# Shared residual transposes, a merged first load and a rearranged end in a hybrid SSD, attention and PEER block

## The chip, the cores and the metric

The kernel runs on one core of a Trainium2 chip as one program with explicit semaphores. TensorE (PE) multiplies, VectorE (DVE) and ScalarE (ACT) work on SBUF and PSUM, GpSimd (POOL) works on SBUF and issues gathers and scatters, SyncE (SP) issues most transfers. The metric is the device time of one execution in microseconds, as the median of three runs. A lower time is better.

## The reference

One layer over 256 tokens of width 2048, fp32 throughout:

- `xn = rmsnorm(x)`, then one input projection whose columns go to two head groups: a Mamba-2 scan (16 heads of 64, causal convolution, chunks of 64, gated group norm) and a sliding-window attention with sinks (16 query heads, 2 key heads). Both outputs go through one output projection: `h = x + concat(y_ssd, y_att) @ w_out`.
- PEER: `q = rmsnorm(h) @ wq`; per token and each of 8 heads the 16 best of 128 x 128 product keys give 16 expert numbers and softmax gates; expert e contributes `gate * gelu(u[e] . xn) * v[e]`. The tables `u` and `v` have 16384 rows of 2048 each. `h = h + sum of the contributions`.
- The output is `rmsnorm(h) * norm_f_g`.

## The kernel before, in words

**Layout.** In the first part all activations lie transposed: feature on the partition, 256 tokens (T) on the free axis, 16 tiles of 128 features. `x_sb` and `h_sb` are such arrays, 128 x 4096; `h_sb` is the residual after the output projection. At the end tokens lie on the partitions. The 256 tokens are split in three: tokens 0 to 63 (the narrow rows, `B_TOK`), 64 to 191 (the wide rows, `A_TOK`; together 192, `DENSE`), and 192 to 255 (the sparse rows, `SPARSE` = 64).

**fp32 out of parts.** A matmul's fp32 operand is cut into a high and a low part: ScalarE copies a piece of 128 x 1024 into `high`, VectorE subtracts it from the raw piece into `low` (L1039, L1046). SP loads the pieces into a ring of slots, and each load waits until VectorE is done with the slot.

**Stages.** (1) Start: eleven warm-up products on zeros (`WARM`, L2061), while SP loads x in five parts (`X_PARTS`) among the halves of the first two weight chunks (L482 to L490). ScalarE multiplies each tile of x with its gain (`gain_x`, L694), VectorE makes the low part (`low_x`, L1082), and TensorE begins with the first quarter of each chunk (`first_quarter`, L2075 to L2077). (2) Projection, scan, attention, output projection. (3) Query: for each of 16 chunks of `wq` a product, a `query_step` on ScalarE and one on VectorE, and the scores. Behind the first three chunks TensorE transposes the sparse tokens of `h_sb` (16 transposes, L2329) into rows 0 to 63 of PSUM banks 4 to 7. ScalarE copies these rows to `acc_s[0:64]` (L913), and VectorE sets the other 64 rows of `acc_s` to zero (L1593); `acc_s` later sums the experts of the sparse tokens, in two halves. SP saves the 192 dense columns of `h_sb` to `h_scratch` in HBM (L520), since its place is used again. (4) The u table, 128 chunks; VectorE does the routing beside it. (5) The v table, 128 chunks: TensorE adds each chunk's contribution for the narrow rows (`narrow_rows`, banks 4 to 7, L2360 and L2362) and the wide rows (`wide_rows`, banks 0 to 3, L2371). The narrow rows' weights stand beside a low part of 64 columns, so rows 0 to 63 of banks 4 to 7 collect the high products and rows 64 to 127 the low ones. The very first products of the narrow rows start the banks afresh. Sparse tokens are done by gathers (GpSimd) and `sparse_unit` (VectorE, L1800). Early in this stage SP loads the saved residual back into `h_back` (L568), and after 16 chunks TensorE adds it by 32 transposes (`add_h`, L2408): 16 of 64 tokens into the narrow banks, 16 of 128 tokens into the wide banks.

**The end.** When the narrow banks are complete, ScalarE copies their low rows out (L1002) and VectorE adds them to rows 0 to 63 (L1841). The final norm of the narrow rows: ScalarE squares and sums (L1010), VectorE forms the variance, ScalarE the square root (L1015), VectorE the inverse with a correction step (`last_inverse`, L1865 to L1870). The left half of the columns is multiplied with the gains by VectorE (`gained`, L1848) and scaled by GpSimd (L656), the right half in one VectorE instruction (`scaled`, L1880) after the inverse. The wide rows go the same way behind them: left half with the gains by VectorE (`gained_bank`, L1876) and scaled by ScalarE (L1025), right half by `scaled`. SP's queue stores the narrow right half, the narrow left half and the wide right half, in this order (L575); ScalarE's queue stores the wide left half (L1027).

**Order.** Each engine runs its own list, written out by hand. `own` on VectorE counts its own steps for the waits on itself. `taken`, `used`, `lo_done` and the like are semaphores that pass buffers on.

Of the kernel before, what the change touches and what calls it, by code (L numbers as in the profile page):

```python
# [14 lines left out]
F32 = mybir.dt.float32  # L15
F32R = mybir.dt.float32r
U32 = mybir.dt.uint32
ALU = mybir.AluOpType
# [4 lines left out]
P = 128  # L23
# [24 lines left out]
DT_WIDE = P // DT_GROUPS  # L48
X_PARTS = ((0, 2), (2, 4), (4, 8), (8, 12), (12, 16))
BC_TILES = 2 * GROUPS  # L50
# [13 lines left out]
ZERO_CHUNKS = 4  # L64
WARM = 11
PIECE = 1024
# [52 lines left out]
def build(nc, x_t, small, id_iota, w_in, w_out, w_q, keys, u_tab, v_tab, g_f, out):  # L119
    h_scratch = nc.dram_tensor("h_scratch", (P, KT * DENSE), F32).ap()  # L120
    cs_scratch = nc.dram_tensor("cs_scratch", (1, SSD_HEADS * BLK), F32).ap()
# [6 lines left out]
    with ExitStack() as ctx:  # L128
        def sb(stack, name, cols, dt=F32):
            return stack.enter_context(nc.sbuf_tensor(name, [P, cols], dt))  # L130
# [21 lines left out]
        w_odd = sb(ctx, "w_odd", 2 * DENSE + SPARSE, F32R)  # L152
        h_back = sb(ctx, "h_back", KT * DENSE)
        g_last = sb(ctx, "g_last", D)
        raw_more = sb(ctx, "raw_more", 2 * PIECE)
        sb(ctx, "unused", 2 * KT * T - 2 * DENSE - SPARSE - KT * DENSE - D - 2 * PIECE)
        with ExitStack() as inputs:
# [150 lines left out]
        consts_in = sem("consts_in")  # L308
        x_in = [sem(f"x_in{k}") for k in range(5)]
        keys_in = sem("keys_in")  # L310
# [16 lines left out]
        tile_lo = sem("tile_lo")  # L327
        h_summed = sem("h_summed")
        h_squared = sem("h_squared")
        x_summed = sem("x_summed")  # L330
        dve_own = sem("dve_own")
# [123 lines left out]
        def _(sp):  # L455
# [26 lines left out]
            load_x(0)  # L482
            load_x(1)
            load_half(0, 0, w_in[W_BC])
            load_half(1, 0, w_in[W_BC + 1])
            load_x(2)
            load_x(3)
            load_half(0, 1, w_in[W_BC])
            load_half(1, 1, w_in[W_BC + 1])
            load_x(4)  # L490
            sp.wait_ge(first_lo, 2)
# [27 lines left out]
            by_tile = lambda t, n: t.rearrange("p (k t) -> p k t", t=n)  # L519
            sp.dma_start(by_tile(h_scratch, DENSE), by_tile(h_sb, T)[:, :, 0:DENSE]).then_inc(h_saved, 16)  # L520

# [40 lines left out]
            for e in range(3, N_KEYS):  # L562
                load_rows(2 * e)
                load_rows(2 * e + 1)
                if e - 3 < H_PARTS:
                    n = KT * DENSE // H_PARTS
# [94 lines left out]
        def _(act):  # L661
# [43 lines left out]
            act.wait_ge(x_in[0], 32)  # L705
            gain_x(0)
            gain_x(1)
            act.wait_ge(x_in[1], 16)
            gain_x(2)
            gain_x(3)  # L710
            cut_quarter(0, 0)
            cut_quarter(0, 1)
            cut_quarter(1, 0)
            act.wait_ge(x_in[2], 16)
            for kk in range(4, 8):
                gain_x(kk)
            cut_quarter(1, 1)
            act.wait_ge(x_in[3], 16)
            gain_x(8)
# [5 lines left out]
            cut_quarter(0, 3)  # L725
            act.wait_ge(x_in[4], 16)
            for kk in range(12, 16):
# [182 lines left out]
            for m in range(4):  # L910
                query_step(m, m % 2)
            act.wait_ge(h_turned, 1)
            nc.scalar.activation(acc_s[0:SPARSE].rearrange("p (b n) -> p b n", b=4), ps[0:SPARSE, 4:8, :],  # L913
                                 ACT.Copy).then_inc(h_tok_ok, 1)
# [107 lines left out]
            square_sums(4, 1, 1, all_rows, a_sq, a_col)  # L1022
            last_sqrt(1, all_rows, a_col)
            act.wait_ge(a_inverse, 1)
            nc.scalar.activation(a_out[0], a_sq[0], ACT.Copy, scale=a_col[:, 7:8]).then_inc(a_left_ok, 1)  # L1025
# [5 lines left out]
        def _(dve):  # L1031
# [97 lines left out]
            own.settle()  # L1129
            V.tensor_tensor(sq_sb[:, 0:T], sq_sb[:, 0:T], sq_sb[:, T:2 * T], ALU.add).then_inc(x_summed, 1)  # L1130
            dve.wait_ge(small_in, 48)
# [382 lines left out]
            def out_low(m):  # L1514

                a, b = m * T, (m + 1) * T
                if m < KT - 1:
                    add_square(m, m % 2)
                else:
                    dve.wait_ge(h_squared, KT)  # L1520
                    own.settle()
                    V.tensor_tensor(h_sum, h_sum, h_sq[m % 2], ALU.add).then_inc(h_summed, 1)
# [68 lines left out]
            for m in range(2):  # L1591
                query_step(m, m)
            own.step(V.memset(acc_s[SPARSE:], 0.0))  # L1593
            with dve.Fori(1, KT // 2 - 1) as i:
                own.enter(i - 1, 2)
                for j in range(2):
                    query_step(2 * i + j, j)
            own.leave(KT // 2 - 2)
            for m in range(KT - 2, KT):
                query_step(m, m % 2)  # L1600
# [276 lines left out]

            def scaled(n, rows, dst, col):

                return V.scalar_tensor_tensor(out=by_bank(dst[1][rows]), in0=ps[rows, 6 - 4 * n:8 - 4 * n, :],  # L1880
                                              scalar=col[rows, 7:8], in1=by_bank(g_part(1, rows)),
                                              op0=ALU.mult, op1=ALU.mult)

            first_var(0, half_s, b_col)
            own.step(gained(0, 0, half_s, b_sq))
            second_var(0, half_s, b_col)
            dve.wait_ge(last_root, 1)
            last_inverse(half_s, b_col, b_inverse)
            scaled(0, half_s, b_out, b_col).then_inc(b_right_ok, 1)
            first_var(1, all_rows, a_col)  # L1890
# [4 lines left out]
            last_inverse(all_rows, a_col, a_inverse)  # L1895
            scaled(1, all_rows, a_out, a_col).then_inc(a_right_ok, 1)


        @block.tensor
        def _(pe):  # L1900
# [99 lines left out]
            def sum_x():  # L2000
                pe.wait_ge(small_in, 48)
                pe.wait_ge(x_summed, 1)
                sum_tiles(7, 0, [0], sq_sb).then_inc(summed, 1)
# [303 lines left out]
            def sum_h():  # L2307
                pe.wait_ge(h_summed, 1)
                sum_tiles(7, 0, [0], h_sum).then_inc(summed, 1)
# [43 lines left out]

            def narrow_rows(par, hf, start=False, stop=False):

                vh, vl = table_piece(par, hf)
                w = w_t[par]
                acc = [ps[:, 4 + 2 * hf + n, :] for n in range(2)]
                for n in range(2):
                    mm(acc[n], w[:, DENSE:DENSE + 2 * SPARSE], vh[n], start=start, stop=False, skip_group_check=True)  # L2360
# [20 lines left out]
            def expert_rows(e, par, start=False):  # L2381
# [22 lines left out]

            def add_h(rows, bank, at):

                for k in range(KT):
                    mm(ps[0:rows, bank + k // 4, (k % 4) * P:(k % 4 + 1) * P], h_back[:, k * DENSE + at:k * DENSE + at + rows],  # L2408
                       ident, start=False, stop=False, is_transpose=True, skip_group_check=True)
# [98 lines left out]
```

## Time and profile before

| | us |
|---|---|
| median of three runs | 1710.43 (1710.02 to 1710.83) |
| profiled execution | 1711.51 |
| its span, first to last instruction | 1709.6 |

| engine | busy us | share of the span |
|---|---|---|
| PE (matmul) | 1696.2 | 99% |
| DVE | 1338.0 | 78% |
| ACT | 926.8 | 54% |
| POOL | 533.3 | 31% |

The profiled execution's time contains some 1.9 us around the span. Busy shares are means over all stages. Matmuls are pipelined, so a matmul's duration overlaps the next one's; what a matmul costs is the distance from one start to the next. A row's "idle before" names the engine, tile and line whose signal ended the idle time.

### The profile page before, as it was taken

What the parts mean: (1) busy time and instruction counts of PE and PEld (TensorE: products, weight loads), DVE (VectorE), ACT (ScalarE), POOL (GpSimd) and SP (SyncE); (2) the same over time, 40 slices, a digit from 0 to 9 for tenths busy, and PEclk for the clock granted to TensorE, in tenths of its full rate; (3) what the DMA queues carried; (4) which work ended last, traced back from release to release, by engine and by line L of the source; (5) the groups of instructions that cost most, each with busy time, mean ns of one, the idle gap of its engine ahead of it and who ended that gap; (6) DMA issues with size and microseconds to landing.
All of it is one profiled execution on the core that took longest, in us unless ns stands there. A gap on an engine that the chain in (4) does not pass through costs nothing.

```text
span 1709.6 us, 26967 instructions
## 1 busy us (share of the span) xinstructions
PE 1696.2 (99%) x9721; PEld 1484.8 (87%) x9721; DVE 1338.0 (78%) x2127; ACT 926.8 (54%) x1591; POOL 533.3 (31%) x337
## 2 busy tenths in 40 slices
PE   9999999999999999999999999999999999999997
PEld 8999998988888888888888888888888888888886
DVE  7888889878999998555555666668878888888887
ACT  7546756544555554554454454455555555555556
POOL 0000000000017887777773000057555412122110
PEclk9999999999999999999999999999999999999999
DMA  7654568786667888778787888899999999999995
GB/s 274 216 204 161 187 199 275 228 243 211 204 199 194 195 197 191 194 198 197 194 194 220 258 265 264 271 363 344 370 333 364 354 366 365 359 366 361 362 333 156
DMA packets 186545, 445.74 MB, mean 261 GB/s; under 512 B 59360, under 2 KB 94448, under 8 KB 177776
## 3 DMA queue, kind: packets, MB, share of 16 engines
q1 hardware_dynamic: 146688, 372.94, 64.9%
q0 software_dynamic: 39504, 71.55, 15.7%
q8 instruction: 23, 0.38, 0.1%
q10 hardware_dynamic: 288, 0.53, 0.1%
q14 instruction: 42, 0.34, 0.1%
HBM read 423.79 MB, written 20.57 MB: 260 GB/s over the span
## 4 chain that ended last, share of the span: by engine, by line
PE 96%; DVE 2%; DMA 1%; ACT 1%; issue 0%; SPq 0%; DVEq 0%; ACTq 0%
PE ps L1928 23%; PE ps L2371 20%; PE ps L1934 12%; PE ps L1914 8%; PE ps L2360 7%; PE ps L2362 7%; PE ps L1912 4%; PE ps L2264 2%; PE ps L1986 2%; PE ps L1987 2%; PE ps L1988 2%; PE ps L2180 1%; DMA raw<-w_in 1%; PE ps L2267 1%; PE ps L2181 1%; PE ps L2182 1%
## 5 line engine op out<-in xcount | busy, mean ns | idle before, releaser
L1039 DVE TENSOR_TENSOR low<-raw,high 128x1024 fp32r<-128x1024 f32 x376 | 457.9, 1222 | 73.2 <-ACT high L674 63.0
L674 ACT ACTIVATE high<-raw 128x1024 fp32r<-128x1024 f32 x376 | 393.2, 1052 | 53.6 <-PE ps L1988 22.9
L1928 PE MATMUL ps<-acts,high 128*128 128x512 f32 x1472 | 350.5, 390 | 0.0
L1928 PEld LDWEIGHTS ps<-acts,high 128*128 128x128 f32 x1472 | 272.6, 188 | 54.2
L667 ACT ACTIVATE high<-raw 128x1024 fp32r<-128x1024 f32 x172 | 182.3, 1061 | 166.1 <-PE ps L2371 162.5
L625 POOL DMA_INDIRECT big<-v_tab,half_sb x64 | 107.5, 1680 | 488.8 <-DVE big L1800 296.6
L1046 DVE TENSOR_TENSOR low<-raw,high 128x1024 fp32r<-128x1024 f32 x172 | 206.3, 1222 | 59.4 <-ACT high L667 58.9
L605 POOL DMA_INDIRECT gate_scratch<-gates_sb,cells_sb x128 | 213.7, 1670 | 66.2 <-issue 66.2
L933 ACT ACTIVATE side<-ps 128x256 f32<-128x256 f32 x128 | 49.1, 384 | 317.4 <-PE ps L1934 214.2
L1934 PEld LDWEIGHTS ps<-acts,low 128*128 128x128 f32 x1472 | 188.7, 191 | 7.2
L1934 PE MATMUL ps<-acts,low 128*128 128x256 f32 x1472 | 190.9, 283 | 0.0
L1628 DVE TENSOR_TENSOR side<-ps,side 128x256 f32<-128x256 f32 x128 | 53.9, 421 | 136.6 <-ACT side L933 136.6
L2371 PE MATMUL ps<-high,w_odd 128*128 128x512 f32 x512 | 157.5, 389 | 0.0
L2371 PE MATMUL ps<-high,w_even 128*128 128x512 f32 x512 | 157.3, 389 | 0.0
L1800 DVE SCALAR_TENSOR_TENSOR big<-big,share_sb 128x2048 f32<-128x2048 f32 x64 | 150.2, 2347 | 0.3
L612 POOL DMA_DIRECT2D half_sb<-swap_sb x4 | 4.5, 1128 | 427.2 <-DVE swap_sb L1724 427.2
L1914 PE MATMUL ps<-acts,high 128*128 128x512 f32 x576 | 137.4, 391 | 0.0
L667 ACT ACTIVATE high<-raw_more 128x1024 fp32r<-128x1024 f32 x84 | 89.2, 1061 | 83.8 <-PE ps L2371 82.4
L1046 DVE TENSOR_TENSOR low<-raw_more,high 128x1024 fp32r<-128x1024 f32 x84 | 101.0, 1223 | 31.3 <-ACT high L667 31.2
L1914 PEld LDWEIGHTS ps<-acts,high 128*128 128x128 f32 x576 | 105.9, 188 | 20.5
L2371 PEld LDWEIGHTS ps<-high,w_even 128*128 128x128 f32 x512 | 96.1, 188 | 20.0
L2371 PEld LDWEIGHTS ps<-high,w_odd 128*128 128x128 f32 x512 | 96.1, 188 | 20.0
(306 smaller groups left out, 3055.7 us busy)
## 6 DMA issues: line engine op xcount, KB each, us to landing
raw<-u_tab SPq DMA_DIRECT2D x256, 512.0 KB, 4.3
raw<-v_tab SPq DMA_DIRECT2D x172, 512.0 KB, 7.4
raw_more<-v_tab SPq DMA_DIRECT2D x84, 512.0 KB, 7.8
raw<-w_in SPq DMA_DIRECT2D x60, 512.0 KB, 4.0
raw<-w_out SPq DMA_DIRECT2D x32, 512.0 KB, 5.2
raw<-w_q SPq DMA_DIRECT2D x32, 512.0 KB, 5.0
gate_scratch<-side SPq DMA_DIRECT2D x32, 384.0 KB, 5.7
big<-gate_scratch SPq DMA_DIRECT2D x16, 768.0 KB, 7.5
```

Of the source, the lines that this page charges most:

```text
L605: nc.gpsimd.indirect_dma_start(out=gate_cells, out_offset=bass.IndirectOffsetOnAxis(ap=ix, axis=0), in_=v, in_offset=None, compute_op=ALU. ...
L667: nc.scalar.activation(slot(high, s), v_raw[q % V_RING], ACT.Copy).then_inc(hi_done, 1)
L674: nc.scalar.activation(slot(high, s), slot(raw, s), ACT.Copy).then_inc(hi_done, 1)
L1039: V.tensor_tensor(slot(low, s), slot(raw, s), slot(high, s).bitcast(F32), ALU.subtract).then_inc(lo_done, 1)
L1046: V.tensor_tensor(slot(low, s), v_raw[q % V_RING], slot(high, s).bitcast(F32), ALU.subtract).then_inc(lo_done, 1)
L1800: V.scalar_tensor_tensor(out=acc_s, in0=row_in[n % ROWS], scalar=share_sb[:, n:n + 1], in1=acc_s, op0=ALU.mult, op1=ALU.add).then_inc(row_ ...
L1914: ins = mm(ps[:, par, :], tile_of(high, kk), both_tiles(kk), start=False, stop=(kk == KT - 1), skip_group_check=True)
L1928: mm(both, tile_of(high, kk), both_of(kk), start=(kk == 0), stop=False, skip_group_check=True)
L1934: ins = mm(acc, tile_of(low, kk), hi_of(kk), start=False, stop=(kk == KT - 1), skip_group_check=True)
L2360: mm(acc[n], w[:, DENSE:DENSE + 2 * SPARSE], vh[n], start=start, stop=False, skip_group_check=True)
L2362: ins = mm(acc[n], w[:, DENSE:DENSE + 2 * SPARSE], vl[n], start=False, stop=stop, skip_group_check=True)
L2371: ins = mm(ps[:, 2 * hf + n, :], wt, v[n], start=start and k == 0, stop=stop and k == 2, skip_group_check=True)
```

## The change: what it does

**Residual.** VectorE no longer clears half of `acc_s` behind `query_step(1)`. In the same place it writes for each of the 16 tiles 128 columns into `acc_s`: the difference of the narrow and the sparse tokens (`tensor_tensor`) and the sparse tokens (`tensor_copy`), and signals `h_fed`. TensorE waits for it and makes 16 transposes of 128 columns: rows 0 to 63 of banks 4 to 7 then hold narrow minus sparse, rows 64 to 127 sparse. ScalarE copies the sparse rows from there to `acc_s[64:128]`, and VectorE clears `acc_s[0:64]` in front of the last two query steps. The banks stay as they are; the first narrow products of stage 5 add to them. When the low rows are added to the high ones at the end, the sparse part cancels and the narrow residual is left. So `add_h` keeps only its 16 transposes for the wide tokens, and only 128 columns a tile are saved and loaded back.

**Start.** x's first four tiles come in one transfer, and x's second part is issued behind the first two weight halves as before. One warm-up product fewer. Two semaphores are merged into `squares_summed`.

**End.** VectorE multiplies the narrow right half with the gains (`gained(0, 1, ...)`) in front of its wait for the square root. ScalarE scales it, behind its last square root and in front of the wide left half.

```
-X_PARTS = ((0, 2), (2, 4), (4, 8), (8, 12), (12, 16))
+X_PARTS = ((0, 4), (4, 8), (8, 12), (12, 16))
-WARM = 11
+WARM = 10
-    h_scratch = nc.dram_tensor("h_scratch", (P, KT * DENSE), F32).ap()
+    h_scratch = nc.dram_tensor("h_scratch", (P, KT * P), F32).ap()
...
             load_x(0)
-            load_x(1)
             load_half(0, 0, w_in[W_BC])
             load_half(1, 0, w_in[W_BC + 1])
+            load_x(1)
             load_x(2)
-            load_x(3)
             load_half(0, 1, w_in[W_BC])
             load_half(1, 1, w_in[W_BC + 1])
-            load_x(4)
+            load_x(3)
...
-            sp.dma_start(by_tile(h_scratch, DENSE), by_tile(h_sb, T)[:, :, 0:DENSE]).then_inc(h_saved, 16)
+            sp.dma_start(by_tile(h_scratch, P), by_tile(h_sb, T)[:, :, SPARSE:DENSE]).then_inc(h_saved, 16)
...
             act.wait_ge(x_in[0], 32)
-            gain_x(0)
-            gain_x(1)
-            act.wait_ge(x_in[1], 16)
-            gain_x(2)
-            gain_x(3)
+            for kk in range(4):
+                gain_x(kk)
...
             act.wait_ge(h_turned, 1)
-            nc.scalar.activation(acc_s[0:SPARSE].rearrange("p (b n) -> p b n", b=4), ps[0:SPARSE, 4:8, :],
+            nc.scalar.activation(acc_s[SPARSE:].rearrange("p (b n) -> p b n", b=4), ps[SPARSE:, 4:8, :],
                                  ACT.Copy).then_inc(h_tok_ok, 1)
...
             last_sqrt(1, all_rows, a_col)
+            act.wait_ge(b_inverse, 1)
+            nc.scalar.activation(b_out[1][half_rows], b_sq[1][half_rows], ACT.Copy,
+                                 scale=b_col[half_rows, 7:8]).then_inc(b_right_ok, 1)
             act.wait_ge(a_inverse, 1)
...
             for m in range(2):
                 query_step(m, m)
-            own.step(V.memset(acc_s[SPARSE:], 0.0))
+            turned_in = acc_s.rearrange("p (k t) -> p k t", t=P)
+            h_tiles = h_sb.rearrange("p (k t) -> p k t", t=T)
+            own.step(V.tensor_tensor(turned_in[:, :, 0:SPARSE], h_tiles[:, :, 0:SPARSE], h_tiles[:, :, DENSE:], ALU.subtract))
+            V.tensor_copy(turned_in[:, :, SPARSE:], h_tiles[:, :, DENSE:]).then_inc(h_fed, 1)
...
             own.leave(KT // 2 - 2)
+            dve.wait_ge(h_turned, 1)
+            own.step(V.memset(acc_s[0:SPARSE], 0.0))
...
             second_var(0, half_s, b_col)
+            own.step(gained(0, 1, half_s, b_sq))
             dve.wait_ge(last_root, 1)
             last_inverse(half_s, b_col, b_inverse)
-            scaled(0, half_s, b_out, b_col).then_inc(b_right_ok, 1)
             first_var(1, all_rows, a_col)
...
             pe.wait_ge(var_ok, 2)
+            pe.wait_ge(h_fed, 1)
             for k in range(KT):
-                ins = nc.tensor.transpose(ps[0:SPARSE, 4 + k // 4, k % 4 * P:(k % 4 + 1) * P],
-                                          h_sb[:, k * T + DENSE:(k + 1) * T], ident)
+                ins = mm(ps[:, 4 + k // 4, k % 4 * P:(k % 4 + 1) * P], acc_s[:, k * P:(k + 1) * P], ident,
+                         start=(k % 4 == 0), stop=False, is_transpose=True, skip_group_check=True)
             ins.then_inc(h_turned, 1)
...
                         pe.wait_ge(lo_done, 2 * c + hf + 1)
-                        narrow_rows(par, hf, start=True)
+                        narrow_rows(par, hf)
...
             pe.wait_ge(h_in, 16 * H_PARTS)
-            add_h(SPARSE, 4, 0)
-            add_h(P, 0, SPARSE)
+            for k in range(KT):
+                mm(ps[:, k // 4, (k % 4) * P:(k % 4 + 1) * P], h_back[:, k * P:(k + 1) * P],
+                   ident, start=False, stop=False, is_transpose=True, skip_group_check=True)
```

## Rows read from the trace of the kernel before

**Rows 1.** The page, part 4: the chain that ended last, by engine.

```profile
PE 96%; DVE 2%; DMA 1%; ACT 1%; issue 0%; SPq 0%; DVEq 0%; ACTq 0%
```

**Rows 2.** Waits of TensorE, longest: us in total, times, longest us.

```profile
PE ps L2075 <- DVE low L1091: 2.0, 2, 1.3
```

**Rows 3.** Windows: busy us of each engine, granted clock, DMA share, GB/s; v stage.

```profile
1140.00:1200.00 60.00, 60.00 (x266) 49.68 (x265) 48.20 (x47) 33.77 (x55) 45.10 (x26) 1.00 0.96 351
```

**Rows 4.** Waits of ScalarE between 1100 and 1700 us, same columns as Rows 2.

```profile
ACT high L667 <- PE ps L2371: 245.0, 242, 4.3
...
ACT high L667 <- DMA raw<-v_tab: 3.6, 4, 1.8
```

**Rows 5.** Timeline of TensorE around `add_h`: start us, us, instruction, count.

```profile
1261.67 3.66 PE L2408 MATMUL ps<-consts,h_back 128*64 128x128 f32 x32
1265.08 0.70 PE L2360 MATMUL ps<-high,w_even 128*128 128x512 f32 x2
```

**Rows 6.** Timeline of TensorE in the query stage.

```profile
324.17 1.91 PE L2329 MATMUL ps<-consts,big 128*64 128x128 f32 x16
325.84 3.89 PE L1928 MATMUL ps<-b_all,high 128*128 128x512 f32 x16
```

**Rows 7.** Timeline of VectorE in the query stage, idle time before in brackets.

```profile
323.52 0.42 DVE L1506 TENSOR_TENSOR acts<-big,acts 128x256 fp32r<-128x256 f32 x1
324.43 1.76 DVE L1593 MEMSET big<- 64x2048 f32 x1 [0.48 <-issue]
...
399.38 0.42 DVE L1578 TENSOR_TENSOR big<-ps,big 128x256 f32<-128x256 f32 x1 [2.92 <-ACT big L904]
```

**Rows 8.** VectorE's groups by form: busy us, mean ns of one, idle before.

```profile
L1039 DVE TENSOR_TENSOR low<-raw,high 128x1024 fp32r<-128x1024 f32 x376 | 457.9, 1222 | 73.2 <-ACT high L674 63.0
...
L1279 DVE TENSOR_SCALAR big<-big 128x256 f32<-128x256 f32 x16 | 5.6, 349 | 0.1
L1279 DVE TENSOR_SCALAR big<-big 128x128 f32<-128x128 f32 x16 | 4.5, 281 | 0.0
```

**Rows 9.** Timeline of ScalarE at the start.

```profile
8.76 0.63 ACT L699 ACTIVATE high<-raw 128x512 fp32r<-128x512 f32 x1 [1.16 <-DMA raw<-w_in]
10.04 1.71 ACT L694 ACTIVATE acts<-big,side 128x256 fp32r<-128x256 f32 x4 [0.65 <-DMA big<-x_t]
```

**Rows 10.** Windows of the start, TensorE alone: busy, clock, DMA share, GB/s.

```profile
2.00:3.00 1.00, 1.00 (x5) 1.00 0.88 239
...
4.00:5.00 1.00, 1.00 (x7) 1.00 1.01 317
```

**Rows 11.** Timeline of VectorE in the tail.

```profile
1698.05 1.21 DVE L1848 TENSOR_TENSOR big<-ps,g_last 64x1024 f32<-64x1024 f32 x1
...
1699.84 0.15 DVE L1865 RECIPROCAL big<-big 64x1 f32<-64x1 f32 x1 [0.27 <-ACT big L1015]
...
1700.47 1.28 DVE L1880 SCALAR_TENSOR_TENSOR big<-ps,big,g_last 64x1024 f32<-64x1024 f32 x1
```

**Rows 12.** Timeline of ScalarE in the tail.

```profile
1702.76 0.20 ACT L1015 ACTIVATE big<-big 128x1 f32<-128x1 f32 x1 [0.95 <-DVE big L1860]
1703.88 1.15 ACT L1025 ACTIVATE big<-big 128x1024 f32<-128x1024 f32 x1 [0.92 <-DVE big L1870]
```

**Rows 13.** Timeline of GpSimd in the tail.

```profile
1700.54 2.85 POOL L656 TENSOR_SCALAR big<-big 64x1024 f32<-64x1024 f32 x1 [9.27 <-DVE big L1870]
```

**Rows 14.** Windows of the tail, columns as in Rows 3.

```profile
1700.70:1702.80 2.10, 0.00 (x0) 0.00 (x0) 1.99 (x5) 1.15 (x5) 2.10 (x1) 1.00 0.00 0
1702.80:1704.20 1.40, 0.00 (x0) 0.00 (x0) 1.29 (x5) 0.48 (x2) 0.58 (x1) 0.98 0.85 187
1704.40:1705.70 1.30, 0.00 (x0) 0.00 (x0) 0.76 (x1) 0.63 (x1) 0.00 (x0) 0.50 0.91 202
1706.20:1708.20 2.00, 0.00 (x0) 0.00 (x0) 0.00 (x0) 0.00 (x0) 0.00 (x0) 0.50 1.01 401
1708.20:1709.00 0.80, 0.00 (x0) 0.00 (x0) 0.00 (x0) 0.00 (x0) 0.00 (x0) 0.50 0.41 159
```

More of the change, by code:

```diff
@@ L152, in build @@
         w_odd = sb(ctx, "w_odd", 2 * DENSE + SPARSE, F32R)
-        h_back = sb(ctx, "h_back", KT * DENSE)
+        h_back = sb(ctx, "h_back", KT * P)
         g_last = sb(ctx, "g_last", D)
         raw_more = sb(ctx, "raw_more", 2 * PIECE)
-        sb(ctx, "unused", 2 * KT * T - 2 * DENSE - SPARSE - KT * DENSE - D - 2 * PIECE)
+        sb(ctx, "unused", 2 * KT * T - 2 * DENSE - SPARSE - KT * P - D - 2 * PIECE)
         with ExitStack() as inputs:
@@ L308, in build @@
         consts_in = sem("consts_in")
-        x_in = [sem(f"x_in{k}") for k in range(5)]
+        x_in = [sem(f"x_in{k}") for k in range(len(X_PARTS))]
         keys_in = sem("keys_in")
@@ L327, in build @@
         tile_lo = sem("tile_lo")
-        h_summed = sem("h_summed")
+        h_fed = sem("h_fed")
         h_squared = sem("h_squared")
-        x_summed = sem("x_summed")
+        squares_summed = sem("squares_summed")
         dve_own = sem("dve_own")
@@ L565, in _ @@
                 if e - 3 < H_PARTS:
-                    n = KT * DENSE // H_PARTS
+                    n = KT * P // H_PARTS
                     a, b = (e - 3) * n, (e - 2) * n
@@ L713, in _ @@
             cut_quarter(1, 0)
-            act.wait_ge(x_in[2], 16)
+            act.wait_ge(x_in[1], 16)
             for kk in range(4, 8):
@@ L717, in _ @@
             cut_quarter(1, 1)
-            act.wait_ge(x_in[3], 16)
+            act.wait_ge(x_in[2], 16)
             gain_x(8)
@@ L725, in _ @@
             cut_quarter(0, 3)
-            act.wait_ge(x_in[4], 16)
+            act.wait_ge(x_in[3], 16)
             for kk in range(12, 16):
@@ L1129, in _ @@
             own.settle()
-            V.tensor_tensor(sq_sb[:, 0:T], sq_sb[:, 0:T], sq_sb[:, T:2 * T], ALU.add).then_inc(x_summed, 1)
+            V.tensor_tensor(sq_sb[:, 0:T], sq_sb[:, 0:T], sq_sb[:, T:2 * T], ALU.add).then_inc(squares_summed, 1)
             dve.wait_ge(small_in, 48)
@@ L1521, in out_low @@
                     own.settle()
-                    V.tensor_tensor(h_sum, h_sum, h_sq[m % 2], ALU.add).then_inc(h_summed, 1)
+                    V.tensor_tensor(h_sum, h_sum, h_sq[m % 2], ALU.add).then_inc(squares_summed, 1)
                 dve.wait_ge(tile_hi, m + 1)
@@ L1876, in gained_bank @@
                 return V.tensor_tensor(a_sq[0][:, n * w:(n + 1) * w], ps[:, n, :], g_last[:, n * w:(n + 1) * w], ALU.mult)
[L1878 to L1882, printed above, removed]
             first_var(0, half_s, b_col)
@@ L1895, in _ @@
             last_inverse(all_rows, a_col, a_inverse)
-            scaled(1, all_rows, a_out, a_col).then_inc(a_right_ok, 1)
+            V.scalar_tensor_tensor(out=by_bank(a_out[1]), in0=ps[:, 2:4, :], scalar=a_col[:, 7:8],
+                                   in1=by_bank(g_part(1, all_rows)), op0=ALU.mult, op1=ALU.mult).then_inc(a_right_ok, 1)
         @block.tensor
@@ L2001, in sum_x @@
                 pe.wait_ge(small_in, 48)
-                pe.wait_ge(x_summed, 1)
+                pe.wait_ge(squares_summed, 1)
                 sum_tiles(7, 0, [0], sq_sb).then_inc(summed, 1)
@@ L2307, in sum_h @@
             def sum_h():
-                pe.wait_ge(h_summed, 1)
+                pe.wait_ge(squares_summed, 2)
                 sum_tiles(7, 0, [0], h_sum).then_inc(summed, 1)
@@ L2352, in table_piece, with narrow_rows @@
                 return [[t[:, s * PIECE + n * 512:s * PIECE + (n + 1) * 512] for n in range(2)] for t in (high, low)]
-            def narrow_rows(par, hf, start=False, stop=False):
+            def narrow_rows(par, hf, stop=False):
                 vh, vl = table_piece(par, hf)
@@ L2359, in narrow_rows @@
                 for n in range(2):
-                    mm(acc[n], w[:, DENSE:DENSE + 2 * SPARSE], vh[n], start=start, stop=False, skip_group_check=True)
+                    mm(acc[n], w[:, DENSE:DENSE + 2 * SPARSE], vh[n], start=False, stop=False, skip_group_check=True)
                 for n in range(2):
@@ L2403, in expert_pairs @@
                         expert_rows(2 * i + j, (C_V_TAB + j) % 2)
[L2405 to L2409, printed above, removed]
             expert_pairs(1, N_KEYS // 8)
             pe.wait_ge(h_in, 16 * H_PARTS)
-            add_h(SPARSE, 4, 0)
-            add_h(P, 0, SPARSE)
+            for k in range(KT):
+                mm(ps[:, k // 4, (k % 4) * P:(k % 4 + 1) * P], h_back[:, k * P:(k + 1) * P],
+                   ident, start=False, stop=False, is_transpose=True, skip_group_check=True)
             expert_pairs(N_KEYS // 8, N_KEYS // 2 - 1)
```

## The prediction

> **What bounds the kernel now.** I read the chain of waits first: 96% of it is TensorE [rows 1], so an edit on another engine counts only where TensorE has to wait for it, and every matmul taken out or wait put in counts in full. The list of TensorE's waits, read second, has five entries, and the two that matter are both for the low parts of the first weight pieces, 2.0 us together [rows 2]; behind them hardly a gap is left up to the last matmul. The windows come third, for the stage in which the kernel passes over the v table and which holds the transposes that go: TensorE is busy 60.00 us of 60, the DMA engines 96% [rows 3]. Two things could bound that, so the waits of ScalarE, which cuts the arriving pieces, decide: 245.0 us in 242 waits for TensorE to free a buffer, 3.6 us in 4 for a transfer into `raw` [rows 4] (one more, of 1.4 us, is for `raw_more`). The transfers keep up, TensorE sets the pace, and there a removed matmul is worth its time. Behind the last matmul comes a tail in which VectorE, ScalarE, GpSimd and the stores share the end. So I look at four places: the start, the query stage at 324 us, the v stage at 1262 us, the tail.
>
> **V stage: 16 transposes go.** The group of 32 transposes runs from 1261.67 to 1265.08 us, 3.41 us, with no gap on either side [rows 5]. Half go: **-1.70 us**. In the stage that [rows 3, 4] show nothing takes their place at once, since ScalarE is the one that waits. The smaller copy of the residual (1.0 MB out and back instead of 1.5 MB) moves beside TensorE-bound work: 0.
>
> **Query stage: a new wait.** Before, TensorE reads `h_sb`, which has long been written, and does 16 transposes from 324.17 to 325.84 us without a wait [rows 6]. After, it first needs `h_fed`, that is two VectorE instructions over 1024 columns which are issued only behind `query_step(1)`. Behind TensorE's wait stands all its remaining work. VectorE's last instruction of that step ends at 323.52 + 0.42 = 323.94 us; what stood in this place, the memset, started at 324.43 us after a gap for which the trace names nothing [rows 7]. So the subtraction starts between 323.94 and 324.43 us. It takes 1.22 us, as a two-input instruction of 128x1024 does [rows 8]. No fp32 copy from SBUF of this size is in the trace. Its bounds are the nearest rows: with one input, 128 more columns cost 0.349 - 0.281 = 0.068 us, which gives 0.349 + 6 x 0.068 = 0.76 us; at the pace of two inputs it is 1.22 us [rows 8]. The copy has one input, so I take 0.76. Start in the middle, 324.19 + 1.22 + 0.76 = 326.17 us, against 324.17: a wait of **+2.0 us**, with ends of 1.6 (early start, the two overlapping by 0.1) and 2.7 (324.43 + 2.44 - 324.17). The transposes now have 128 columns of weights each; at the mixed group's mean of 3.41/32 = 0.107 us against 1.67/16 = 0.104 they cost 16 x 0.003 = **+0.05 us**. The products behind want nothing later from VectorE: the memset of 1.76 us [rows 7] leaves this place, and two instructions of 1.98 us come. It goes behind the loop, in front of step 14, where VectorE sat idle for 2.92 us in front of its first instruction [rows 7]; its wait for `h_turned` was over 70 us earlier: 0. ScalarE's copy changes its rows and not its size: 0.
>
> **Start.** What TensorE waits for last is the first piece of the second weight chunk: ScalarE gets it at 8.76 us after 1.16 us of idleness, and x's second quarter at 10.04 us after 0.65 us [rows 9]. Both lie behind x's first quarter on the same queue. While x moved as two transfers of 2 KB a row, the engines gave 239 GB/s at a share of 0.88; with the weight pieces, 4 KB a row, 317 GB/s [rows 10]. One transfer of 512 KB then takes 1.65 instead of 2.2 us: up to 0.55 us earlier for all that is behind it, since the order of bytes is nearly kept. If the 239 came from starting and not from row size, it is 0. A loss needs x's first two tiles, which now land with the third and fourth, to hold up the first product by more than the second wait hides; TensorE's two gaps of 2.0 us [rows 2] leave room. I take **-0.4 us** (0 to -0.55), which the TensorE-bound work behind keeps. The warm-up loses one of eleven products, in front of the longer of those two gaps: 0.
>
> **The tail.** VectorE sat idle for 0.27 us before the first reciprocal of the narrow rows [rows 11]. The right half's product with the gains (1.21 us, as the left half's) fills this idleness and pushes the reciprocal by 0.94 us; the 1.28 us of the old combined instruction go [rows 11]. All that follows on VectorE is 1.28 - 0.94 = 0.34 us earlier, with it the wide rows' inverse and right half. ScalarE gets one instruction more: its last square root ends at 1702.76 + 0.20 - 0.34 = 1702.62 us, the narrow right half takes 1.15 us, as the nearest one with a scale [rows 12], and the wide left half starts at 1703.77 instead of 1703.88: only 0.1 us earlier. GpSimd's left half starts 0.9 us later and ends at 1700.54 + 0.9 + 2.85 = 1704.3 us [rows 13]. On SP's queue the narrow right half goes first: before, it was ready at 1700.47 + 1.28 = 1701.75 us [rows 11], now at 1703.8; then come the narrow left half at 1704.3 and the wide right half 0.3 us earlier than before.
>
> If only issue times counted, the tail would gain 0.1 to 0.35 us. But stores from 64 rows ran at 202 GB/s with the engines 91% busy, stores from 128 rows at 401 [rows 14]: while a narrow half moves, the engines are not idle, and half of the rate is gone. Before, the first narrow store was over before the wide ones started (window 1702.8 to 1704.2). After, four stores want the lower 64 rows in one stretch: 262 KB of each narrow half, and 262 KB (half) of each wide one, 1.05 MB at 202 GB/s, 5.2 us. The first data moved about 1.1 us behind that readiness (nothing up to 1702.8, then a busy window [rows 14]), so from 1704.9 us this ends at 1710.1. Before, the last window gave 159 GB/s over 0.8 us, 127 KB, which at 401 GB/s are 0.3 us: data moved until about 1708.5. Against that the step is 1.6 us; counted alike for before (786 KB from 1704.4 us, end at 1708.3) it is 1.75. Bounds: -0.35 and +1.75. I take **+1.2 us**, nearer to the upper, since the 202 is a rate at which all engines were busy.
>
> The Trainium skill, page "SBUF — State Buffer", section "Door 1: The DMA port swizzle (why [64,N] ≈ [32,N])", speaks against this edit: partitions 0 to 63 reach only eight of sixteen DMA ports, so the narrow stores and the lower halves of the wide ones share eight. By that rule the step is at the upper end, the whole sum 0.5 us higher; without it the stores would share the 401 GB/s, and the end would be rival A. The trace agrees so far as 202 against 401 goes; that two kinds of stores share the limit no run here shows yet.
>
> **Sum.** -1.70 + 2.0 + 0.05 - 0.4 + 1.2 = +1.15 us. The profiled execution took 1711.51 us (span 1709.6, 1.9 around it), 1.1 above the median; its sum is 1712.7, and on the median of 1710.43 it gives **1711.6 us**. All low ends: 1.6 + 0.05 - 1.70 - 0.55 - 0.35 = -0.95, 1709.5; all high ends: 2.7 + 0.05 - 1.70 + 0 + 1.75 = +2.8, 1713.2.
>
> **Rivals.** *A, the stores don't collide:* they are short, engines might interleave them at 401 GB/s, and the tail ends 0.2 us earlier. For it: narrow stores were never seen beside others, their 202 could be that of a lone small transfer. Against it: the busy share of 0.91. Sum -0.25: 1710.2 us, and with an early `h_fed` 1709.8. *B, the v stage doesn't give the 1.70 back:* the engines' 96% [rows 3] would make TensorE wait for the next piece; [rows 4] speak against it. Sum +2.85: 1713.3 us. *C, slower:* the clock falls in the new wait at 324 us. In the tail the granted clock is still 0.98 between 1702.8 and 1704.2 us, after TensorE had done nothing since 1700.7 at the latest, and 0.50 (1.2 GHz) from 1704.4 [rows 14]. So 3.5 us of silence pass here without a fall; the wait is 2.0, and only two VectorE instructions at twice their price go beyond what these rows cover. Then the wait is 1.6 us longer, the transposes at half the clock cost 1.7 more, and as much again of the product behind them may: 1.15 + 1.6 + 1.7 = +4.45 or more, 1714.9 us. That the shared transposes save nothing is no rival but the forecast itself: 16 go where TensorE was busy, and it waits for 2 us where it wasn't waiting.
>
> **How the numbers follow.** Of this kernel a measurement can tell about 0.2%, 3.4 us, from no change. Forecast 0.62, A 0.26, B 0.06, C 0.04, and 0.02 for something faster that I don't see: no sum of the low ends reaches -3.4. The forecast, A and B lie inside the 3.4 us: same 0.94, slower 0.04 (C), faster 0.02. The range runs from all low ends to just over all high ends and B, 1709.4 to 1713.4 us.
>
> **What would show it.** In the profile after: a wait of TensorE for VectorE's `big` of about 2.0 us near 324 us (under 1.0 refutes the step); the transposes by `h_back` 16, over in 1.7 us; ScalarE's cut of the second chunk's first piece some 0.4 us earlier than 8.76 us; the first reciprocal of the tail later and the last one earlier; the narrow right store issued near 1703.8 us less what the front gained, and the last landing more than 0.5 us later against the last matmul than before. The forecast is wrong if `h_fed` is there before TensorE wants it (then -0.9 us in all), if the last store lands earlier against the last matmul, or if TensorE shows new waits after 1262 us.

## The result and the profile after

The changed kernel takes 1712.33 us, median of 22 runs (1711.92 to 1714.24), against 1709.84 for the kernel before in 22 runs beside it (1709.35 to 1711.09): +2.49 us, ratio 1.0015 with an interval of 1.0009 to 1.0020. That is inside the 0.2% called no change and inside the range; it is more than the +1.15 of the sum, and two of the four terms missed.

The two profiled executions stand only 0.45 us apart (1711.51 before, 1711.96 after, spans 1709.6 and 1710.2), since one of them had bad luck: in that of before a transfer of `w_in` took 12.51 us at 80 us into the span, and TensorE waited twice for what it feeds. The first line is from the chain of waits of before (start, duration), the others from TensorE's waits of before (total, times, longest).

```profile
80.15 12.51 DMA raw<-w_in
...
PE ps L1986 <- DVE big L1156: 0.5, 1, 0.5
PE ps L1986 <- DVE low L1039: 0.5, 1, 0.5
```

Such waits come and go from one execution to the next: the profiles of two of the experiments have the same pair, a third has 0.5 and 0.2 us, and that of the kernel before with only a new end has neither. So I compare stage by stage, from marks on either side of each, and never the whole spans.

**Waits of TensorE after**, all that are listed, columns as above:

```profile
PE ps L2329 <- DVE big L1595: 1.5, 1, 1.5
PE ps L2060 <- DVE side L1078: 1.1, 1, 1.1
PE ps L2074 <- DVE low L1090: 1.1, 1, 1.1
PE ps L2155 <- DVE big L1361: 0.2, 1, 0.2
```

The first is the new wait for `h_fed`. The 2.0 us in two waits of [rows 2] are now one of 1.1. That looks like a gain of 0.9 at the start and is none: the list counts only waiting, and here the first product itself began later (8.70 us, before 7.86), so that the second chunk's wait fell away.

**The query stage after**, timeline of TensorE (start, us, idle before in brackets), then of VectorE; in front of them TensorE's scores before the change:

```profile
323.73 0.60 PE L2320 MATMUL ps<-big 128*128 128x128 f32 x4
```

```profile
322.51 0.60 PE L2319 MATMUL ps<-big 128*128 128x128 f32 x4
324.61 1.94 PE L2329 MATMUL ps<-consts,big 128*128 128x128 f32 x16 [1.49 <-DVE big L1595]
326.30 3.90 PE L1927 MATMUL ps<-b_all,high 128*128 128x512 f32 x16
```

```profile
322.31 0.42 DVE L1505 TENSOR_TENSOR acts<-big,acts 128x256 fp32r<-128x256 f32 x1
322.64 1.22 DVE L1594 TENSOR_TENSOR big<-big 128x1024 f32<-128x1024 f32 x1
323.78 0.68 DVE L1595 COPY big<-big 128x1024 f32<-128x1024 f32 x1
```

From the start of the scores in front to that of the transposes it is 2.10 us; before it was 324.17 - 323.73 = 0.44 [rows 6]. The step costs 1.66 us. The transposes take 1.69 us against 1.67.

**The v stage after**, TensorE: 16 transposes, and the next product 1.67 us behind their start.

```profile
1262.14 1.91 PE L2408 MATMUL ps<-consts,h_back 128*128 128x128 f32 x16
1263.81 0.71 PE L2360 MATMUL ps<-high,w_even 128*128 128x512 f32 x2
```

Against [rows 5] TensorE is 0.47 us late in front of them and 1.27 early behind: 1.74 us gained. The last matmul starts at 1698.70, before at 1700.01 us: 1.31 early, so nothing of this is given back.

**The start**, timeline of ScalarE before, then after, then windows after with TensorE alone (busy, clock, DMA share, GB/s):

```profile
3.81 0.91 ACT L694 ACTIVATE acts<-big,side 128x256 fp32r<-128x256 f32 x2 [1.11 <-DMA side<-small]
...
6.45 1.15 ACT L699 ACTIVATE high<-raw 128x512 fp32r<-128x512 f32 x2 [0.47 <-DMA raw<-w_in]
```

```profile
5.09 1.71 ACT L693 ACTIVATE acts<-big,side 128x256 fp32r<-128x256 f32 x4 [2.38 <-DMA side<-small]
7.29 1.15 ACT L698 ACTIVATE high<-raw 128x512 fp32r<-128x512 f32 x2 [0.50 <-DMA raw<-w_in]
9.05 0.63 ACT L698 ACTIVATE high<-raw 128x512 fp32r<-128x512 f32 x1 [0.61 <-DMA raw<-w_in]
```

```profile
2.00:3.00 1.00, 1.00 (x5) 1.00 0.84 211
3.00:4.00 1.00, 1.00 (x5) 1.00 0.78 212
4.00:5.00 1.00, 1.00 (x5) 1.00 1.03 384
```

The second chunk's first piece reaches ScalarE at 9.05 us, before at 8.76 [rows 9]. With 4 KB a row x moved at 211 GB/s, not at 317 [rows 10]. The first wait is named after `small`, the 8 KB that hold the gains, which ScalarE's own queue loads and which share a semaphore with x's first part: they landed 4.3 us after their issue, before 3.0. In all seven profiles with the merged transfer it is 4.3 or 4.4 us, in the six with five parts 3.0 to 3.4.

**The tail**, first TensorE's last instructions and SP's queue before; then after, timeline of TensorE's last instructions, VectorE, GpSimd, ScalarE and the issuing queues:

```profile
1700.01 0.61 PE L2371 MATMUL ps<-high,w_odd 128*128 128x512 f32 x2
...
1701.77 3.77 SPq L575 DMA_DIRECT2D out<-big  x3
```

```profile
1698.70 0.61 PE L2371 MATMUL ps<-high,w_odd 128*128 128x512 f32 x2
...
1699.33 0.14 DVE L1869 RECIPROCAL big<-big 64x1 f32<-64x1 f32 x1
...
1700.02 2.85 POOL L655 TENSOR_SCALAR big<-big 64x1024 f32<-64x1024 f32 x1 [10.05 <-DVE big L1874]
...
1701.16 1.13 ACT L1021 ACTIVATE big<-big 64x1024 f32<-64x1024 f32 x1
...
1702.17 1.28 DVE L1894 SCALAR_TENSOR_TENSOR big<-ps,big,g_last 128x1024 f32<-128x1024 f32 x1
1702.20 1.13 ACT L1024 ACTIVATE big<-big 128x1024 f32<-128x1024 f32 x1
1702.32 1.80 SPq L574 DMA_DIRECT2D out<-big  x3
1703.36 0.36 ACTq L1026 DMA_DIRECT2D out<-big  x1
```

The narrow right half is ready at 1701.16 + 1.13 = 1702.29 us and its store is issued at once, 3.01 us behind the end of the last matmul (1699.31). Before, SP issued its first store at 1701.77, and the last matmul ended at 1700.62: 1.15 us. So the first store is 1.86 us later against the last matmul. The whole tail, from there to the end of the span, is 1710.2 - 1699.31 = 10.89 us, before 1709.6 - 1700.62 = 8.98: +1.91.

The stores, out of the view of transfers from 1698 to 1711 us: GB/s in 40 bins of 0.325 us, then each store with its KB (of 1024 bytes here, of 1000 in the text: 256.0 are 262) and the median us from issue to landing; first before, then after.

```profile
GB/s 0 0 0 0 0 0 0 0 0 0 0 0 0 0 0 214 202 214 176 0 227 202 202 176 290 403 403 416 391 403 403 403 114 0 0 0 0 25 0 0
...
out<-big SPq DMA_DIRECT2D x2, 256.0 KB, 2.9
out<-big ACTq DMA_DIRECT2D x1, 512.0 KB, 3.2
out<-big SPq DMA_DIRECT2D x1, 512.0 KB, 3.8
```

```profile
GB/s 0 0 0 0 0 0 0 0 0 0 0 0 0 0 0 0 76 265 202 202 202 214 126 239 189 202 164 391 403 391 416 391 403 227 139 0 0 0 0 0
...
out<-big SPq DMA_DIRECT2D x2, 256.0 KB, 3.9
out<-big ACTq DMA_DIRECT2D x1, 512.0 KB, 5.2
out<-big SPq DMA_DIRECT2D x1, 512.0 KB, 6.2
```

Read these lines as one stretch. Before, it runs from bin 15 to 32: two blocks of four bins at about 202 GB/s (the two narrow halves), a gap of one bin, then the wide ones at 403. After, it runs from bin 16 to 34, about as long (5.8 us against 5.6), but against the last matmul it begins some 1.8 us later. The wide stores are issued early and wait in it: their landing takes 5.2 and 6.2 us instead of 3.2 and 3.8.

### The profile page after: what moved, and what is told of

Read it like the earlier page. It is cut to its first block, busy times and chain, and to the rows that moved or that the text cites. A ratio compares the mean times of both kernels' runs of the same rounds, so it can differ in the third digit from the quotient of the medians.

```text
span 1710.2 us, 26935 instructions
## 1 busy us (share of the span) xinstructions
PE 1695.2 (99%) x9703; PEld 1484.2 (87%) x9703; DVE 1339.4 (78%) x2129; ACT 927.7 (54%) x1592; POOL 535.7 (31%) x337
## 4 chain that ended last, share of the span: by engine, by line
PE 96%; DVE 2%; ACT 1%; DMA 0%; issue 0%; SPq 0%; DVEq 0%; ACTq 0%
PE ps L1927 22%; PE ps L2371 20%; PE ps L1933 12%; PE ps L1913 8%; PE ps L2360 7%; PE ps L2362 7%; PE ps L1911 4%; PE ps L2263 2%; PE ps L1985 2%; PE ps L1986 2%; PE ps L1987 2%; PE ps L2179 1%; PE ps L2266 1%; PE ps L2180 1%; PE ps L2181 1%; PE ps L1943 1%
```

## The experiments

Theories: 1, the sum of the prediction with its mechanisms (the stores share the lower 64 rows; the wait for `h_fed` is paid in full; the merged transfer helps). Rivals: the stores don't collide and the tail is not their doing (A); the v stage gives nothing back (B); the extra loss is the start's, from the merged transfer or from the shorter warm-up. Medians are of 11 runs, each against the kernel before in the same series (1709.85 to 1710.13). In brackets stand the ratio on record, which is not always that of the two medians, and its interval. The intervals are some 3 us wide, so that medians alone do not carry steps below 1.5 us: these rest on the marks in the traces.

**The end undone.**

```
-            act.wait_ge(b_inverse, 1)
-            nc.scalar.activation(b_out[1][half_rows], ...).then_inc(b_right_ok, 1)
...
-            own.step(gained(0, 1, half_s, b_sq))
...
+            V.scalar_tensor_tensor(out=by_bank(b_out[1][half_s]), ...).then_inc(b_right_ok, 1)
```

> The changed kernel with the end of the kernel before (VectorE scales the narrow right half in one instruction behind the inverse). Theory 1: the tail of the changed kernel costs 1.9 us, because the narrow right store is issued 2 us later and then shares the lower 64 rows with the other three; against the kernel before, the start (0.3 us) is left and the query wait and the v stage cancel: +0.3 to +0.8 us, and the time from the last matmul to the end is back at 9 us. Theory 2: the new end is free (earlier VectorE makes up for the later store) and the loss comes from the query stage: +2.5 us as for the whole change.

1710.62 us, +0.74 against before (1.0004, 0.9995 to 1.0013), so 1.7 less than the changed kernel; its tail is 8.8 us. The end is the largest loss.

**The start undone**: five parts of x, eleven warm-up products, as before.

> The changed kernel with x in five parts and eleven warm-up products, as before. Theory 1: the start loses 0.3 us in the changed kernel, so +2.2 us against the kernel before, and ScalarE has the second chunk's first piece at 8.8 instead of 9.05 us. Theory 2: the 0.3 us are the scatter of single executions, the start is worth nothing either way: +2.5 us and the same first times. Theory 3 (as predicted): the merged transfer helps by 0.4 us: +2.9 us.

1711.53 us, +1.65 (1.0009, 1.0000 to 1.0018), 0.8 less than the changed kernel: the start costs instead of gaining. Its profiled execution was its longest (1714.07) and can't say where: a first weight piece came at 8.04 us, TensorE waited 3.04 us for it, and between 11 and 14 us the granted clock was 0.50 (1.2 GHz). The scores in front of the transposes start at 324.42 us there, in the changed kernel at 322.51.

**The transposes one product later**, with `h_fed` as it is:

```
+            product(C_WQ + 3, (C_WQ + 1) % 2, paired=True, **query)
+            scores(2, 0)
             pe.wait_ge(h_fed, 1)
...
-            with pe.Fori(1, PEER_HEADS - 1) as i:
+            product(C_WQ + 4, (C_WQ + 2) % 2, paired=True, **query)
+            scores(3, 1)
+            with pe.Fori(2, PEER_HEADS - 1) as i:
```

> The changed kernel with TensorE's 16 query-stage transposes one product later (behind the fourth chunk's product and scores), so that VectorE's two instructions lie beside that product. Theory 1: TensorE's wait of 1.7 us for them disappears and nothing takes its place: 1.7 us less than the changed kernel, +0.8 us against the kernel before. Theory 2: the products behind then wait for VectorE or ScalarE instead: no change, +2.5 us.

1710.64 us, +0.76 (1.0005, 0.9996 to 1.0014): 1.69 less than the changed kernel, by the 1.66 of the wait. TensorE in that stage:

```profile
328.51 0.60 PE L2319 MATMUL ps<-big 128*128 128x128 f32 x4
328.96 1.91 PE L2331 MATMUL ps<-consts,big 128*128 128x128 f32 x16
330.62 0.71 PE L1927 MATMUL ps<-b_all,high 128*128 128x512 f32 x2
```

There are 0.45 us between scores and transposes, as before the change: the wait is gone, and none came in its place.

**The shared transposes alone**, one product later; start and end as before the change.

> Only the shared transposes, with the wait hidden (one product later), the start and the end of the kernel before. Theory 1: the parts add up: the 1.7 us of the v stage are left, -1.7 us against the kernel before, 1708.1 us. Theory 2: the v stage does not give the time back when it isn't given away earlier (the transfers then set its pace): 0 us.

1708.28 us, -1.60 (0.9991, 0.9982 to 1.0001), the lowest of all: the v stage's 1.7 us, which B denied. Nine of its 11 runs lie below the lowest of 33 of the kernel before (1709.14), though the interval touches 1.

**The end alone**, on the kernel before.

> The kernel before with the new end alone. Theory 1: the tail grows from 9.0 to 10.9 us and the time by 1.9 us. Theory 2: part of the 1.9 us comes from the other edits (which move the tail against the transfers): +0.5 us or less.

1711.86 us, +2.01 (1.0013, 1.0004 to 1.0022); tail 11.13 us. The loss is the end's own and needs nothing of the other edits.

**Other rows.** In the changed kernel the narrow right half's store, at the same time and of the same size, reads rows 64 to 127 of a tile of the same shape (gains in place of the results):

```
+            sp.wait_ge(b_right_ok, 1)
+            sp.dma_start(out[0:SPARSE, HALF_D:], g_last[SPARSE:, HALF_D:]).then_inc(stored, 16)
```

> The changed kernel, except that the store of the narrow right half (262 KB, same queue, same moment) reads partitions 64 to 127 of the gains instead of partitions 0 to 63 of the result; that quarter of the narrow rows' output is therefore the gains. Theory 1: the stores share a limit of the lower 64 partitions; they now carry 786 KB each side instead of 1.05 MB below, at 210 GB/s 1.2 us less: the tail takes 9.7 instead of 10.9 us and the time is 1.3 us above the kernel before. Theory 2: the stores share one limit for all bytes, or it is the late issue alone that costs: nothing changes, 10.9 us and +2.5 us.

1712.77 us, +2.92 (1.0015, 1.0006 to 1.0024): by the median no better than the changed kernel's +2.49. The stores from 1698 us on:

```profile
GB/s 0 0 0 0 0 0 0 0 0 0 0 0 0 0 0 0 0 176 202 214 202 151 290 328 277 277 366 429 416 454 416 353 164 113 13 0 0 0 0 0
```

The store from the upper rows alone also runs at 202 GB/s. Where stores overlap, the bins read 277 to 328 instead of 126 to 239, which speaks for some cost of shared rows; the tail is 10.47 us against 10.89, some 0.4 of the 1.9. This does not refute a limit of the lower rows, though. The moved store went nearly alone: it lands 3.0 us after its issue, as the first store of the changed kernel does, against a median of 2.9 for the two narrow ones before. Behind its 1.3 us the lower rows still have 786 KB to carry, 3.9 us at 202 GB/s, so with such a limit the stores take 5.2 us as well. The 1.2 us less of theory 1 would need both sides to start together.

**Narrow stores early.** First the right one, then both, issued when the inverse is there, with gains in place of the results (these parts of the output then hold the gains); all computing stays.

```
+            sp.wait_ge(b_inverse, 1)
+            sp.dma_start(out[0:SPARSE, HALF_D:], g_last[0:SPARSE, HALF_D:]).then_inc(stored, 16)
...
+            sp.dma_start(out[0:SPARSE, 0:HALF_D], g_last[0:SPARSE, 0:HALF_D]).then_inc(stored, 16)
```

> The changed kernel with the narrow right half's store issued 2.3 us earlier, as soon as the narrow rows' inverse is there (about where the kernel before issued it, against the last matmul); it stores 64 rows of the gains instead of the result, since that isn't there yet. VectorE, ScalarE and GpSimd do all they do in the changed kernel. Theory 1 (a 64-row store takes all engines for 1.3 us wherever it reads, stores on one queue follow each other, so the late store puts its 1.3 us into the tail): the tail falls from 10.9 to 9.6 us, +1.2 us against the kernel before. Theory 2 (the 1.9 us come from ScalarE's additional instruction and the later starts): 10.9 us and +2.5 us. Theory 3 (the lateness of this one store is all): 9.0 us or less, +0.6 us.

> The same, and the narrow left half's store is issued early as well (also 64 rows of the gains); the wide right store still waits for both narrow results. Theory 1: another 1.3 us less data time in the tail, which is then set by the wide stores alone: 8.5 to 8.8 us, +0.2 us against the kernel before. Theory 2: no change, 10.9 us and +2.5 us. Theory 3: as with one early store, +0.6 us.

The right one early: 1712.21 us, +2.08 (1.0009, 1.0000 to 1.0018), tail 9.97 us. Both: 1710.81, +0.68 (1.0000, 0.9991 to 1.0009), tail 8.58. The first median is unclear: its runs scatter from 1710.95 to 1713.62, and its profiled one, itself the median, lost time far from the edit. There the warm-up was over sooner, TensorE waited 1.87 us and began its first product at 8.62 us, not later than in the changed kernel (8.70), but then its clock fell. Windows of TensorE (columns as at the start, behind the length) in this run, then in that of the other rows, where the wait in front of the first product was 2.32 us:

```profile
9.00:12.00 3.00, 3.00 (x16) 0.50 1.00 344
```

```profile
9.00:12.00 3.00, 2.84 (x24) 1.00 1.02 347
```

At 0.50 (1.2 GHz) the products start 0.21 us apart instead of 0.12, and the scores in front of the transposes start at 323.73 us, 1.22 later than in the changed kernel. Why the clock fell in one and not in the other is open. The tail can be read, 0.9 shorter than the change's, and the lowest runs agree with the tails: 1711.92 us for the changed kernel, 0.34 less with the other rows, 0.97 less with the right one early, 2.36 less with both, where the tails are 0.42, 0.92 and 2.31 shorter. The stores, right early, then both:

```profile
GB/s 0 0 0 0 0 0 0 0 0 0 0 0 0 202 214 202 189 0 0 0 0 0 189 214 214 164 139 240 403 403 416 441 403 429 303 76 0 0 0 0
```

```profile
GB/s 0 0 0 0 0 0 0 0 0 0 0 0 0 0 214 202 214 189 227 202 214 151 0 126 391 416 403 403 391 378 403 315 0 0 0 0 0 25 25 0
```

With both out of the way the wide halves move at about 400 GB/s at once, and the tail is 2.3 us shorter than the change's and 0.4 below before's. The wide left store is issued 4.05 us behind the end of the last matmul, before the change 4.44: the earlier VectorE (0.34 us by the prediction) shows in the tail only then.

**The merged transfer alone**, and **ten warm-up products alone**, each on the kernel with the shared transposes.

> The shared transposes with the wait hidden, the old end, eleven warm-up products, and x's first quarter in one transfer. Theory 1: the merged transfer lands its first tiles 1.2 us later and the pieces behind it 0.4 us later: ScalarE has the second chunk's first piece near 9.1 us, and the time is 0.4 us above that of the version with x in five parts, -1.2 us against the kernel before. Theory 2: the later start comes from the warm-up count: piece at 8.7 us, -1.6 us.

> The same with x in five parts and ten warm-up products. Theory 1: ten instead of eleven changes nothing: second chunk's first piece near 8.7 us, -1.6 us against the kernel before; the 20 warm-up instructions take 4.9 us at the old pace of 0.245 us. Theory 2: with ten the warm-up runs at the slower pace seen in the changed kernel (6.4 us for 20) and the first products start later: -1.2 us.

1708.87 us (-0.98; 0.9995, 0.9986 to 1.0004) and 1708.58 (-1.27; 0.9992, 0.9983 to 1.0001): 0.59 and 0.30 above the shared transposes alone. With the merged transfer, timeline of ScalarE and windows of the start:

```profile
9.09 0.63 ACT L698 ACTIVATE high<-raw 128x512 fp32r<-128x512 f32 x1 [0.72 <-DMA raw<-w_in]
...
2.00:3.00 1.00, 1.00 (x5) 1.00 0.95 219
3.00:4.00 1.00, 1.00 (x5) 1.00 0.82 212
```

In the seven profiles with the merged transfer the piece is at ScalarE at 9.04 to 9.14 us; in five of the six with five parts at 8.54 to 8.96 (the sixth is the disturbed one above). So some 0.4 us are lost, near the scatter. The 0.30 of the warm-up is not shown: 20 or 22 of its matmuls took 5.16 to 6.51 us, regardless of which.

**The wide right half in two pieces** of 512 columns, made and stored one after the other, to overlap computing and storing; on the shared transposes alone.

> The version with only the shared transposes (wait hidden, old start and end), with the wide right half made and stored in two pieces of 512 columns. Theory 1: the stores' times add up from the first issue on; the first piece is issued 0.6 us earlier and rows of 2 KB move as fast as rows of 4 KB: 0.4 us less, -2.0 us against the kernel before. Theory 2: rows of 2 KB take as long as rows of 4 KB did at half the width, so the tail grows by 0.6 us: -1.0 us.

1709.58 us, -0.55 (0.9994, 0.9985 to 1.0003), tail 9.53 us against 8.96 without the split: no gain to be had here. Against the last matmul its last data move 0.15 us later; why the span ends another 0.4 later stays open.

## Why the prediction came out as it did

*Class, direction and range*: right. No mechanism was worth 3.4 us, and in the profile of the changed kernel the granted clock is 1.00 up to the last matmul. That the range held says little, since it was wide enough for rivals A and B too: the sum missed by 1.3 us, and the start and the tail missed in the same direction.

*V stage, -1.70*: right. 1.74 between the marks, 1.60 in the medians of the shared transposes alone. Reading ScalarE's waits against the engines' 96% [rows 3, 4] decided it rightly; B falls.

*Query wait, +2.0 (1.6 to 2.7)*: right in kind, the size is the low end, 1.66. The subtraction started at 322.64 us, when the last instruction of the step was not yet over (322.31 + 0.42 = 322.73): the unnamed gap in front of the memset [rows 7] belonged to the memset and not to the place. And the copy took 0.68 us, under the 0.76 taken. The Trainium skill, page "VectorE: DVE Perf Modes", section "The perf-mode tier table (the rule you actually need)", gives an fp32 `tensor_copy` in SBUF twice the pace of an fp32 `tensor_tensor`. The trace nearly agrees, 0.68 against 1.22. C falls: no row of the transposes is longer than at the full clock. Its small chance was in part luck: it leaned on 3.5 us of silence without a fall [rows 14], and at the start of the run with the right store early the clock fell behind a wait of 1.87 us.

*Wider transposes, +0.05*: 1.69 against 1.67, +0.02.

*Start, -0.4 (0 to -0.55)*: wrong in sign. The step that failed: the 239 GB/s were put down to the 2 KB rows. With 4 KB rows it was 211 and 212; over all profiles the rate between 2 and 3 us is 181 to 239 GB/s with five parts and 198 to 219 with the merged one. So it goes with the first microseconds and not with the row size. The bound "If the 239 came from starting and not from row size, it is 0" left out the loss: ScalarE starts on x at 5.09 us instead of 3.81, and the weight pieces came later too, the first at 7.29 instead of 6.45 us, the second chunk's about 0.4 us late. The late x is not what counts last, since ScalarE waits another 0.50 us for `raw` behind it. Measured: +0.3 in the profiles, +0.59 and +0.8 in the medians. Why the pieces behind come later although the bytes in front are the same is open; the DMA engines' share at 3 to 4 us was 0.78 against 0.98 before, but 0.78 also stood once with five parts (ten warm-up products).

*Tail, +1.2 (-0.35 to +1.75)*: mis-sized; measured +1.91 and, with the end alone, +2.15 in the tail and +2.01 in the medians. The working gave 1.6 to 1.75 (1.8 by its own two ends, 1710.1 and 1708.3), and I shaded it towards a case that left the stores independent. Whether its law, a limit of the lower rows, is right stays open: 1.05 MB through the lower rows at 202 GB/s take 5.2 us, and two narrow halves at 202 and two wide ones at 401, one after another, take 1.3 + 1.3 + 1.3 + 1.3 = 5.2 us too. Moving one store to the other rows did not tell them apart, since that store moved nearly alone. What the runs show: a store of 64 rows takes the time of a wide one of twice the bytes, from either half, and late narrow stores push the wide ones back. Before, the first narrow half was over, and the second nearly, by the time the wide halves were ready; that room was free. The edit put both into the stretch of the wide ones: the right half 1.86 us later, because it waits for ScalarE behind the last square root, the left half 0.8 later (GpSimd starts 0.71 us behind the last matmul, before 0.08 ahead of its end [rows 13]), because the inverse moved behind `gained`. The stretch stays about as long and begins 1.8 us later. Rival A, independent stores, falls. The rule of the Trainium skill that the prediction weighed, page "SBUF — State Buffer", section "Door 1: The DMA port swizzle (why [64,N] ≈ [32,N])", gives 64 partitions of either half eight of the sixteen ports. The rates of single stores agree with it (202 from either half, 401 from all rows); that the shared half decides the end no run here shows.

*The sum*: -1.74 + 1.66 + 0.02 + 0.6 + 1.91 = +2.45 (0.6 is the start by the merged transfer alone; with the 0.3 of the profiles it is +2.15, with the 0.8 +2.65), measured +2.49. The parts alone add up alike: -1.60 (shared transposes), +1.69 (wait), +0.59 (merged transfer), +2.01 (end) = +2.69.

## What to carry to other kernels

A new wait on the engine that sets the time costs its whole length, but the wait can be put behind the next piece of that engine's work: here one product of room turned about nothing (-1.60 + 1.69) into -1.60 us. At the end of a kernel look at the first store too, not only at the last: small stores that move while others still compute are free, and the same stores 1.9 and 0.8 us later pushed the wide ones back by 1.8 here, so work that shortens the computing chain and delays the first store loses. Price a store by the time it keeps the engines busy (262 KB from 64 rows as long as 524 KB from 128), not by its bytes; of this change the shared transposes one product later are worth keeping, and nothing else.

## What was not expected of the hardware

A store of 64 rows runs at 202 GB/s from rows 64 to 127 as well as from 0 to 63. Cutting x into rows of 4 KB instead of 2 KB gave no rate at the start (211 against 239 GB/s), and 8 KB on another queue landed 1.3 us later beside it. TensorE's clock fell to 0.50 at the start in two of the thirteen profiles, once behind a wait of 1.87 us, and stayed at 1.00 behind one of 2.32 us; it cost over 1 us. One transfer of `w_in` took 12.17 to 12.51 us in four of the profiles, with 0.7 to 1.0 us of waiting behind it; in the others the longest transfer there took 8.6 to 11.2 us, without such a wait: single executions are no measure for steps of this size unless they are cut at marks.
